# Four modulation blocks of layer 1 leave the weave of the scans and join the two behind the token transposes

## The chip, the cores and the metric

The kernel runs on one core of one Trainium2 chip. The metric is the device time of one execution in microseconds (us). Two changes in time can be told apart here only when they differ by more than about 0.2%, which is 2.8 us.

## The reference

Two consecutive layers of a diffusion trunk work on 384 tokens of width 1024, all in 32-bit floats: 128 context tokens and 256 latent tokens. Layer 0 mixes tokens with a gated linear recurrence (the scans) beside a long convolution, layer 1 with two kinds of attention. Each layer ends in a mixture of 16 experts. Every sub-layer is normalised and then shifted, scaled and gated by vectors that come from a conditioning vector:

```
def adaln(cvec, w, b):
    m = jax.nn.silu(cvec) @ w + b              # w: (1024, 6*1024), once for context, once for latent
    m = m.reshape(cvec.shape[:-1] + (1, 6, D_MODEL))
    return [m[..., i, :] for i in range(6)]

for l in range(DEPTH):                         # DEPTH = 2, w_mod[l] is 24 MB
    m_ctx, m_lat = adaln(c_ctx, w_mod[l], b_mod[l]), adaln(c, w_mod[l], b_mod[l])
    h = modulate(rms_norm(x, norm1_g[l]), shift=m[0], scale=m[1])
    x = x + m[2] * mixer(h)
    h = modulate(rms_norm(x, norm2_g[l]), shift=m[3], scale=m[4])
    x = x + m[5] * hier_moe(h)                 # top-1 group, then top-2 experts in it
```

Nothing in layer 0 reads a modulation vector of layer 1, so those products may be computed at any time before layer 1 needs them.

## The kernel before

**Blocks.** The weights of the projections and modulations are streamed as blocks of 128x4096 floats (2 MB) through three slots of a buffer `ring` (`load_blocks`, L529). Each `w_mod[l]` makes 12 such blocks, `("mod", l, 0)` to `("mod", l, 11)`. The order of the blocks is the order in which the program uses them (`STREAM`), and block n goes to slot n mod 3. Its load is issued by SyncE (SP), which first waits until the last matmul of block n-3 is done (L533 to L538). SP issues in order: a load that waits holds back all the later ones.

**A modulation step** (`modulation`: L1535 on TensorE, L723 on ScalarE, L985 on VectorE): TensorE runs 8 matmuls of 512 columns with 32 rows of output each (L1542) into a PSUM bank; ScalarE copies the bank to `ada` (L728); TensorE transposes it with 4 small matmuls (L1548); VectorE reduces and adds the bias (L991, L994). TensorE waits for ScalarE between its two parts.

**The order by hand.** `STEPS0` (L113) is one list for layer 0, and all engines walk it. In L120 `scans_with` (L91) mixes the steps of the six scan units (`decays`, `products`, `outputs`, and per tile `square_heads`, `scale_heads`) with a list of fillers: the forget gates `fb`, the projection `g`, modulation blocks, and five of the eight output tiles of `("out", 0, 1)`. It divides the length of the whole filler list by the number of gaps (L103), so a shorter list puts less into each gap. `decays` is TensorE, then exponentials on ScalarE (L922 to L926), then scaling on VectorE (L1114 to L1121). `products` is L1788 and L1794 on TensorE, then the states on VectorE (L1150). `outputs` is L1816 and L1819. `square_heads` is a chain on ScalarE (L935 to L939) and one product on VectorE (L1413), and `scale_heads` starts with 4 transposes (L1905) that wait for it.

**Behind the scans** come the output projection (L1872), the second norm (L1556), the routing logits (L1590, L1595), 24 transposes of the tokens (L1601), and then, in layer 0 only, `LATE_MODS` (L124). On VectorE these late modulations stand in the middle of `route`: the first half of the routing goes before them, and the second half stands behind them. After it come `cum` (L1609 to L1611), the gather of the tokens (L1629), four broadcasts (L1651), and the loop over pairs of experts, which begins with the gate matmuls (L1667).

**The first expert blocks.** `load_experts` (L543) runs on SP after all the blocks of the layer. A pair of experts needs six blocks of 2 MB: gate, up and down for side 0, which use the slots of `ring`, and the same for side 1, which use a second buffer in `arena`. SP issues first the side-0 block whose slot frees first (`load_first(order[0])`), then the three of side 1, then the two others of side 0:

```
order = sorted(range(3), key=lambda kind: STREAM.index(last[kind]))
load_first(order[0])
...
for kind in range(3):
    load(0, kind, 1)
for kind in sorted(order[1:]) if layer == 0 else order[1:]:
    load_first(kind)
```

PSUM banks are handed out in rotation (8 of them) in program order, so a matmul that opens a bank waits for the reader of what stood there eight groups earlier.

Of the kernel before, what the change touches and what calls it, by code (L numbers as in the profile page):

```python
# [2 lines left out]

# [48 lines left out]
MODS = [("mod", layer, b) for layer in range(DEPTH) for b in range(MOD_BLOCKS)]  # L71
# [5 lines left out]
def even_groups(name):  # L77

    return NT if name in ("v", "ff", "fb") else 4


def project(name):
    return [("even", name, j) for j in range(even_groups(name))]


def out_half(layer, half):

    return [("out", layer, half, j) for j in range(KD)]


def scans_with(fillers):  # L91

    stages = [("decays", 0)]
    for u in range(len(UNITS)):

        stages += ([("decays", u + 1)] if u + 1 < len(UNITS) else []) + ([("scale_heads", UNITS[u - 1][1])] if u > 3 else [])
        stages += [("products", u), ("outputs", u)] + ([("square_heads", UNITS[u][1])] if u > 2 else [])
    share = {"decays": 1, "products": 2, "outputs": 1, "square_heads": 0, "scale_heads": 0}
    length = {"even": 4, "out": 2, "mod": 2}
    left = sum(length[f[0]] for f in fillers)  # L100
    gaps = sum(share[stage[0]] for stage in stages)
    steps, fillers, owed = [], list(fillers), 0.0
    per_gap = left / gaps  # L103
    for stage in stages:
        steps.append(stage)
        owed += per_gap * share[stage[0]]
        while fillers and owed >= length[fillers[0][0]] / 2:
            owed -= length[fillers[0][0]]
            steps.append(fillers.pop(0))
    return steps + fillers  # L110
# [6 lines left out]
    *project("hy2"), *MODS[8:10],  # L117
    *project("q"), ("zt",), ("even", "v", 0), ("dft",), ("even", "v", 1), ("even", "v", 2), *MODS[10:11], ("inv",),
    *project("ff"), *MODS[11:13],
    *scans_with(project("fb") + MODS[13:15] + project("g") + MODS[15:22] + out_half(0, 1)[:5]),  # L120
    *out_half(0, 1)[5:7], ("scale_heads", UNITS[-1][1]), out_half(0, 1)[7], *out_half(0, 0),
]

LATE_MODS = MODS[22:]  # L124


ODD_COLUMN = {"qc": 0, "kv": 1, "qd": 2, "kd": 3, "vd": 4}
# [47 lines left out]
def block_of(step):  # L175
    return step if step[0] == "mod" else step[:3] if step[0] == "out" else step[:2]


BLOCKS = [list(dict.fromkeys(block_of(step) for step in steps if step[0] in ("mod", "even", "odd", "out"))) for steps in STEPS]
BLOCKS[0] += LATE_MODS  # L180
STREAM = BLOCKS[0] + BLOCKS[1]
# [66 lines left out]
def groups_of(layer, step):  # L248

    kind, u = step[0], step[-1]  # L250
    if kind == "attend":
        return ([("S", u, m) for m in maps(u)] if u < len(ATTN) else []) + (
            [("PT", u - 2)] if 2 <= u < len(ATTN) + 2 else []) + ([("O", u - 3)] if u >= 3 else [])
    if kind == "mod":
        return [("ada", *step[1:]), ("adt", *step[1:])]
    if kind in ("decays", "products", "outputs"):
        return [("scan", u, g) for g in SCAN_GROUPS[kind]]
    if kind == "square_heads":
        return [] if layer == 0 else [("heads", u)]
    if kind == "scale_heads":  # L260
        return [("ot", u)] if layer == 0 else []
    return {
        "sum1": [("norm1", 0)], "hf3": [("hf3", i, half) for i in range(NT) for half in range(2)], "apply1": [],
        "G": [("G", g) for g in range(len(FILTER_DFT))], "zt": [("zt", i) for i in range(NT)],
        "dft": [(g, s) for s in range(len(SIGNAL_DFT)) for g in ("Ur", "Ui")], "inv": [("inv", ch) for ch in range(4)],
        "rope": [], "sums": [], "lambda": [],
    }.get(kind, [step])


def plan_banks():  # L270

    banks = Banks()
    for layer in range(DEPTH):
# [11 lines left out]
        if layer == 0:  # L285
            for step in LATE_MODS:
                for group in groups_of(0, step):
# [9 lines left out]
def trunk_kernel(nc, params_d, hypar_d, consts_d, hyconst_d, x_d, s0_d, ck_d, cv_d, dk_d, dv_d,  # L297
                 proj_d, moe_d, y_d, state_d, ock_d, ocv_d, odk_d, odv_d):
    banks = plan_banks()
    with ExitStack() as ctx:  # L300
# [107 lines left out]
        def freed(eng, *name):  # L408

            b, n = banks.at[name]  # L410
            eng.wait_ge(bank_free[b], n)
# [263 lines left out]
        def _(act):  # L675
# [47 lines left out]
            def modulation(layer, b):  # L723

                if mods_done[0] >= 2:
                    full(act, "adt", *MOD_ALL[mods_done[0] - 2])
                full(act, "ada", layer, b)
                nc.scalar.activation(ada[:, mods_done[0] % 2, :], bank("ada", layer, b)[:, :], ACT.Copy).then_inc(free_of("ada", layer, b), 1)  # L728
                mods_done[0] += 1

            def experts(layer):
# [13 lines left out]
                if layer == 0:  # L745
                    for step in LATE_MODS:
                        modulation(*step[1:])
# [226 lines left out]
        def _(dve):  # L974
# [10 lines left out]
            def modulation(layer, b):  # L985

                full(dve, "adt", layer, b)
                b_mod = pr("b_mod").rearrange("p (l n) -> p l n", l=DEPTH)[:, layer, 4 * b : 4 * b + 4]
                now = mod[:, layer, 4 * b : 4 * b + 4, :]

                V.tensor_reduce(now, bank("adt", layer, b)[:, :].rearrange("p (n g s) -> p n s g", n=4, g=4)[:, :, 0:2, :],  # L991
                                AX_X, ALU.add).then_inc(free_of("adt", layer, b), 1)
                freed(dve, "adt", layer, b)
                biased = V.tensor_tensor(now, now, b_mod.unsqueeze(2).to_broadcast([P, 4, 2]), ALU.add)  # L994
                which, chunk = b // 6, 4 * b - 24 * (b // 6)
                if KD <= chunk < 2 * KD:

                    link(biased)
                    k = slice(chunk - KD, chunk - KD + 4)
                    gain = (n1, n2)[which][:, layer, k].unsqueeze(2).to_broadcast([P, 4, 2])  # L1000
                    V.scalar_tensor_tensor(gs[:, layer, which, k, :], mod[:, layer, 4 * b : 4 * b + 4, :], 1.0, gain,
                                           ALU.add, ALU.mult).then_inc(mod_ready, 1)
                else:
                    biased.then_inc(mod_ready, 1)
                dve.wait_ge(mod_ready, MOD_ALL.index((layer, b)) + 1)
# [179 lines left out]
            def route(layer):  # L1185
# [38 lines left out]
                if layer == 0:  # L1224
                    for step in LATE_MODS:
                        modulation(*step[1:])
# [293 lines left out]
        def _(pe):  # L1520
# [14 lines left out]
            def modulation(layer, b):  # L1535


                w = loaded(index[("mod", layer, b)])
                ps = open_bank("ada", layer, b)
                for k in range(KD):  # L1540
                    rows = slice(BLK * (k % 4), BLK * (k % 4) + BLK)
                    ins = mm(ps[rows, :], condT[:, k, :], w[:, k, :], start=k < 4, stop=k >= 4)  # L1542
                ins.then_inc(full_of("ada", layer, b), 1)
                n = MOD_ALL.index((layer, b))
                freed(pe, "ada", layer, b)
                ps = open_bank("adt", layer, b)
                for m in range(4):
                    ins = nc.tensor.transpose(ps[:, P * m : P * m + P], ada[:, n % 2, P * m : P * m + P], ident)  # L1548
                ins.then_inc(full_of("adt", layer, b), 1)
# [32 lines left out]
            def experts(layer):  # L1582
# [20 lines left out]
                if layer == 0:  # L1603
                    for step in LATE_MODS:
                        modulation(*step[1:])
# [9 lines left out]
                if layer == 0:  # L1615
                    for step in LATE_MODS:
                        freed(pe, "adt", *step[1:])
# [472 lines left out]
```

## Time and profile before

| | us |
|---|---|
| median of 3 runs (1401.87 to 1404.12) | 1402.37 |
| span of the profiled execution | 1398.8 |
| TensorE matmul busy | 1282.6 (92%) |
| VectorE busy | 520.5 (37%) |
| ScalarE busy | 363.2 (26%) |

The profile gives the span of its execution, from the first to the last instruction. The timed median lies 3.6 us above it, which is the start and end around the span. A time that is worked out on the profile's own clock is therefore a difference against 1398.8, and is carried over to 1402.37.

### The profile page before, as it was taken

What the parts mean: (1) busy time and instruction counts of PE and PEld (TensorE: products, weight loads), DVE (VectorE), ACT (ScalarE), POOL (GpSimd) and SP (SyncE); (2) the same over time, 40 slices, a digit from 0 to 9 for tenths busy, and PEclk for the clock granted to TensorE, in tenths of its full rate; (3) what the DMA queues carried; (4) which work ended last, traced back from release to release, by engine and by line L of the source; (5) the groups of instructions that cost most, each with busy time, mean ns of one, the idle gap of its engine ahead of it and who ended that gap; (6) DMA issues with size and microseconds to landing.
All of it is one profiled execution on the core that took longest, in us unless ns stands there. A gap on an engine that the chain in (4) does not pass through costs nothing.

```text
span 1398.8 us, 16830 instructions
## 1 busy us (share of the span) xinstructions
PE 1282.6 (92%) x6124; PEld 677.0 (48%) x6125; DVE 520.5 (37%) x1253; ACT 363.2 (26%) x657; POOL 38.9 (3%) x79
## 2 busy tenths in 40 slices
PE   4899999989896999999999989899886999999997
PEld 1445544555463455444545544455544545555444
DVE  3332042443535233222343255545533233333225
ACT  4221102332223111111111145645631111111110
POOL 0000001010001000000000010000010000000000
PEclk9899999999997999999999999999998999999999
DMA  9544524235628059991649703121070999559181
GB/s 386 236 180 181 210 115 167 112 141 231 259 69 353 1 238 409 411 381 67 293 178 409 313 23 128 61 76 61 1 300 1 382 412 409 237 231 410 78 360 45
DMA packets 22601, 299.10 MB, mean 214 GB/s; under 512 B 2592, under 2 KB 3744, under 8 KB 4640
## 3 DMA queue, kind: packets, MB, share of 16 engines
q1 hardware_dynamic: 21744, 295.94, 51.7%
q0 software_dynamic: 816, 2.62, 0.6%
q8 instruction: 25, 0.41, 0.1%
q14 instruction: 16, 0.13, 0.0%
HBM read 295.67 MB, written 2.88 MB: 213 GB/s over the span
## 4 chain that ended last, share of the span: by engine, by line
PE 81%; DVE 9%; ACT 5%; issue 3%; DMA 1%; DVEq 0%; ACTq 0%
PE bank L1667 21%; PE bank L1686 11%; PE bank L1579 10%; PE bank L1629 9%; PE bank L1571 8%; PE bank L1872 6%; DVE cT L1321 3%; PE bank L1542 2%; PE bank L1639 2%; PE bank L1556 2%; PE bank L1794 2%; DMA ring<-in_proj 1%; PE bank L1548 1%; PE bank L1640 1%; PE bank L1729 1%
## 5 line engine op out<-in xcount | busy, mean ns | idle before, releaser
L1667 PE MATMUL bank<-ring,arena 128*64 128x512 f32 x672 | 294.1, 596 | 13.5 <-issue 12.8
L1667 PE MATMUL bank<-arena 128*64 128x512 f32 x672 | 294.6, 597 | 0.0
L1667 PEld LDWEIGHTS bank<-ring,arena 128*64 128x64 f32 x672 | 90.8, 137 | 183.0 <-issue 182.4
L1579 PE MATMUL bank<-ring,hT 128*128 128x512 f32 x384 | 171.8, 603 | 4.3 <-ACT hT L704 4.3
L1686 PE MATMUL bank<-ring,arena 128*64 128x512 f32 x336 | 148.7, 595 | 0.0
L1686 PE MATMUL bank<-arena 128*64 128x512 f32 x336 | 148.7, 595 | 0.0
L1629 PE MATMUL bank<-arena,hT 128*128 128x128 f32 x1104 | 133.3, 281 | 11.2 <-DVE arena L1291 11.2
L1629 PEld LDWEIGHTS bank<-arena,hT 128*128 128x128 f32 x1104 | 128.9, 196 | 28.4 <-issue 28.4
L1314 DVE TENSOR_TENSOR arena<-bank,arena 128x512 f32<-128x512 f32 x21 | 14.5, 691 | 293.0 <-PE bank L1667 293.0
L1579 PEld LDWEIGHTS bank<-ring,hT 128*128 128x128 f32 x384 | 73.1, 194 | 91.6 <-issue 90.6
L1571 PE MATMUL bank<-hT,ring 128*128 128x384 f32 x320 | 107.7, 497 | 4.3 <-ACT hT L704 2.5
L1667 PEld LDWEIGHTS bank<-arena 128*64 128x64 f32 x672 | 90.7, 137 | 0.0
L1321 DVE TENSOR_TENSOR cT<-bank,cT 128x512 f32<-128x512 f32 x126 | 86.9, 690 | 6.5
L1686 PEld LDWEIGHTS bank<-ring,arena 128*64 128x64 f32 x336 | 44.3, 137 | 91.7 <-issue 91.7
L1872 PE MATMUL bank<-cT,ring 128*128 128x384 f32 x256 | 85.4, 490 | 0.0
L1571 PEld LDWEIGHTS bank<-hT,ring 128*128 128x128 f32 x320 | 61.8, 194 | 48.3 <-issue 6.3
L786 ACT ACTIVATE high<-bank,arena 128x512 fp32r<-128x512 f32 x42 | 28.9, 688 | 158.0 <-PE bank L1686 158.0
L774 ACT ACT_TABLE_LOAD x21 | 26.9, 1283 | 152.3 <-PE bank L1667 152.3
L1639 PE MATMUL bank<-high,owner 128*128 128x512 f32 x138 | 62.3, 452 | 3.1 <-ACT arena L758 1.7
L1872 PEld LDWEIGHTS bank<-cT,ring 128*128 128x128 f32 x256 | 48.5, 192 | 32.5 <-issue 1.5
L758 ACT ACTIVATE arena<-bank 128x512 f32<-128x512 f32 x46 | 27.5, 597 | 118.4 <-PE bank L1629 118.4
L1640 PE MATMUL bank<-low,owner 128*128 128x512 f32 x138 | 54.5, 395 | 0.0
(288 smaller groups left out, 1352.7 us busy)
## 6 DMA issues: line engine op xcount, KB each, us to landing
ring<-in_moe SPq DMA_DIRECT2D x48, 2048.0 KB, 9.5
arena<-in_moe SPq DMA_DIRECT2D x48, 2048.0 KB, 13.9
ring<-in_proj SPq DMA_DIRECT2D x41, 2048.0 KB, 8.7
arena<-in_hyconst SPq DMA_DIRECT2D x1, 2432.0 KB, 15.6
xT<-in_x SPq DMA_DIRECT2D x1, 1536.0 KB, 11.3
out_y<-xT SPq DMA_DIRECT2D x8, 192.0 KB, 1.9
par<-in_params SPq DMA_DIRECT2D x1, 1209.0 KB, 5.5
con<-in_consts SPq DMA_DIRECT2D x1, 935.5 KB, 7.3
```

Source lines behind the costliest of these rows:

```text
L786: nc.scalar.activation(high[:, HALF * half : HALF * half + HALF], psum[half][:, :], ACT.Identity, scale=weight).then_inc(sems["high_ready" ...
L1321: V.tensor_tensor(y[:, t, half], psum[SCATTER_BANK + m % 3][:, :], y[:, t, half], ALU.add).then_inc(sems["summed"], 1)
L1542: ins = mm(ps[rows, :], condT[:, k, :], w[:, k, :], start=k < 4, stop=k >= 4)
L1556: ins = mm(ps[:, 0:T], ones, hT[:, k, :], start=k == 0, stop=k == KD - 1)
L1571: ins = mm(ps[:, 0:T], w[:, k, P * m : P * m + P], src[:, k, :], start=k == 0, stop=k == KD - 1)
L1579: ins = mm(ps[:, :], src[:, k, P * i : P * i + P], w[:, k, :], start=k == 0, stop=k == KD - 1)
L1629: ins = mm(psum[GATHER_BANK + k // 4][:, P * (k % 4) : P * (k % 4) + P], h_rows[:, i, P * k : P * k + P], mo["sel"][:, i, :], start=i == 0 ...
L1639: mm(psum[SCATTER_BANK + m % 3][:, :], owner[:, tokens], high[:, cols], start=True, stop=False)
L1640: mm(psum[SCATTER_BANK + m % 3][:, :], owner[:, tokens], low[:, cols], start=False, stop=True).then_inc(sems["scattered"], 1)
L1667: ins = mm(psum[kind][rows, :], mo["hS"][:, k, rows], w[kind][side].rearrange("p (k n) -> p k n", k=KD)[:, k, :], start=k == 0, stop=k == ...
L1686: ins = mm(psum[half][rows, :], mo["hidT"][:, f, rows], wd[:, f, HALF * half : HALF * half + HALF], start=f == 0, stop=f == NF - 1)
L1872: ins = mm(ps[:, 0:T], w[:, k, P * j : P * j + P], cT[:, 4 * half + k, :], start=k == 0, stop=k == 3)
```

## The change

The list of fillers of the scans loses blocks 6 to 9 of layer 1's modulation (`MODS[18:22]`), and `LATE_MODS` gains them. The other lines of the diff are blank lines at the top, so the changed program's line numbers are 19 lower.

```diff
-    *scans_with(project("fb") + MODS[13:15] + project("g") + MODS[15:22] + out_half(0, 1)[:5]),
+    *scans_with(project("fb") + MODS[13:15] + project("g") + MODS[15:18] + out_half(0, 1)[:5]),
     *out_half(0, 1)[5:7], ("scale_heads", UNITS[-1][1]), out_half(0, 1)[7], *out_half(0, 0),
 ]
 
-LATE_MODS = MODS[22:]
+LATE_MODS = MODS[18:]
```

The order of all later fillers shifts as well, since the list is shorter. TensorE first, around the `decays` of unit 2 (L1772, L1776, L1779 before; L1753, L1757, L1760 now). Before:

```order
71 L1779 MATMUL bank<-arena,con 128x512
72 L1542 MATMUL bank<-ring,condT 32x512 x8
73 L1548 MATMUL bank<-con,ada 128x128 x4
74 L1788 MATMUL bank<-arena 128x128 x4
75 L1794 MATMUL bank<-arena 128x512 x4
76 L1542 MATMUL bank<-ring,condT 32x512 x8
77 L1548 MATMUL bank<-con,ada 128x128 x4
78 L1571 MATMUL bank<-hT,ring 128x384 x8
```

Now:

```order
71 L1760 MATMUL bank<-arena,con 128x512
72 L1769 MATMUL bank<-arena 128x128 x4
73 L1775 MATMUL bank<-arena 128x512 x4
74 L1523 MATMUL bank<-ring,condT 32x512 x8
75 L1529 MATMUL bank<-con,ada 128x128 x4
76 L1523 MATMUL bank<-ring,condT 32x512 x8
77 L1529 MATMUL bank<-con,ada 128x128 x4
78 L1797 MATMUL bank<-arena 32x128 x4
```

The products of unit 1 now follow the decays directly, and two modulations stand together behind them.

TensorE again, between the outputs of unit 4 (L1816, L1819 before; L1797, L1800 now) and the transposes of `scale_heads` of tile 2 (L1905 before, L1886 now). Before:

```order
142 L1816 MATMUL bank<-arena 32x128 x4
143 L1819 MATMUL bank<-arena 32x128 x4
144 L1872 MATMUL bank<-cT,ring 128x384 x8
145 L1905 MATMUL bank<-con,cT 128x128 x4
146 L1788 MATMUL bank<-arena 128x128 x4
```

Now:

```order
135 L1797 MATMUL bank<-arena 32x128 x4
136 L1800 MATMUL bank<-arena 32x128 x4
137 L1853 MATMUL bank<-cT,ring 128x384 x4
138 L1886 MATMUL bank<-con,cT 128x128 x4
139 L1769 MATMUL bank<-arena 128x128 x4
```

One output tile (4 matmuls) stands in front of the transposes instead of two.

Third, TensorE behind the token transposes (L1601 before, L1582 now). Before:

```order
163 L1601 MATMUL bank<-con,hT 128x128 x24
164 L1542 MATMUL bank<-ring,condT 32x512 x8
165 L1548 MATMUL bank<-con,ada 128x128 x4
166 L1542 MATMUL bank<-ring,condT 32x512 x8
167 L1548 MATMUL bank<-con,ada 128x128 x4
168 L1609 MATMUL bank<-arena,con 128x48
```

Now, from the second half of the first modulation on:

```order
158 L1529 MATMUL bank<-con,ada 128x128 x4
159 L1523 MATMUL bank<-ring,condT 32x512 x8
160 L1529 MATMUL bank<-con,ada 128x128 x4
161 L1523 MATMUL bank<-ring,condT 32x512 x8
162 L1529 MATMUL bank<-con,ada 128x128 x4
163 L1523 MATMUL bank<-ring,condT 32x512 x8
164 L1529 MATMUL bank<-con,ada 128x128 x4
165 L1523 MATMUL bank<-ring,condT 32x512 x8
166 L1529 MATMUL bank<-con,ada 128x128 x4
167 L1523 MATMUL bank<-ring,condT 32x512 x8
168 L1529 MATMUL bank<-con,ada 128x128 x4
169 L1590 MATMUL bank<-arena,con 128x48
```

Six modulations stand there instead of two. In `STREAM` the last eight blocks of layer 0 were mod 6, 7, 8, 9, `out 1`, `out 0`, mod 10, 11, and are now `out 1`, `out 0`, mod 6 to 11. By the rule of block n-3, the load of mod 9 now waits for mod 6's matmuls, that of mod 10 for mod 7's and that of mod 11 for mod 8's, all three in the late stretch; the first expert block (up, side 0) waits for mod 9's matmuls, and the gate block of side 0 for mod 11's.

## Rows read from the trace of the kernel before

**Rows 1.** The page: span, and shares of the chain that ended last.

```profile
span 1398.8 us, 16830 instructions
PE 81%; DVE 9%; ACT 5%; issue 3%; DMA 1%; DVEq 0%; ACTq 0%
```

**Rows 2.** Timeline of TensorE: start, us, engine, line, operation [idle before <-releaser].

```profile
277.93 1.92 PE L1542 MATMUL bank<-ring,condT 128*32 128x512 f32 x16
282.70 0.66 PE L1548 MATMUL bank<-con,ada 128*128 128x128 f32 x4 [2.85 <-ACT ada L728]
...
284.09 5.29 PE L1794 MATMUL bank<-arena 128*128 128x512 f32 x8
...
308.82 3.60 PE L1794 MATMUL bank<-arena 128*128 128x512 f32 x8
```

**Rows 3.** Timeline of TensorE, later in the weave.

```profile
343.56 0.62 PE L1542 MATMUL bank<-ring,condT 128*32 128x512 f32 x1
...
346.93 1.89 PE L1772 MATMUL bank<-con,arena 128*128 128x256 f32 x8
...
350.05 1.92 PE L1542 MATMUL bank<-ring,condT 128*32 128x512 f32 x16
...
353.84 0.60 PE L1905 MATMUL bank<-con,cT 128*128 128x128 f32 x4
...
358.70 1.92 PE L1542 MATMUL bank<-ring,condT 128*32 128x512 f32 x16
...
365.27 0.42 PE L1816 MATMUL bank<-arena 128*32 128x128 f32 x8
...
367.15 5.43 PE L1872 MATMUL bank<-cT,ring 128*128 128x384 f32 x16
374.01 0.66 PE L1905 MATMUL bank<-con,cT 128*128 128x128 f32 x4 [1.43 <-DVE cT L1413]
```

**Rows 4.** Timeline of ScalarE, first and last row of `square_heads` of tile 2.

```profile
368.13 0.31 ACT L935 ACTIVATE arena<-cT 128x128 f32<-128x128 f32 x1 [3.50 <-DVE cT L1172]
...
372.33 0.20 ACT L939 ACTIVATE arena<-arena 128x4 f32<-128x4 f32 x1
```

**Rows 5.** Timeline of TensorE behind the token transposes.

```profile
435.79 1.92 PE L1542 MATMUL bank<-ring,condT 128*32 128x512 f32 x16
439.57 0.66 PE L1548 MATMUL bank<-con,ada 128*128 128x128 f32 x4 [1.85 <-ACT ada L728]
440.16 2.78 PE L1542 MATMUL bank<-ring,condT 128*32 128x512 f32 x16
443.70 1.12 PE L1548 MATMUL bank<-con,ada 128*128 128x128 f32 x4 [0.76 <-ACT ada L728]
...
464.40 0.61 PE L1667 MATMUL bank<-ring,arena 128*64 128x512 f32 x1 [3.14 <-issue]
```

**Rows 6.** SP's loads of the first expert pair: 417:420, then 440:446.

```profile
L549 SPq DMA_DIRECT2D arena<-in_moe x3: 328/432/531, 418.2 to 419.0; - x3
L549 SPq DMA_DIRECT2D ring<-in_moe x1: 327/327/327, 417.7 to 417.7; - x1
...
DMA to landing us min/median/max: 7.7/14.4/21.1
...
L549 SPq DMA_DIRECT2D ring<-in_moe x2: 327/379/431, 443.0 to 443.4; - x2
...
DMA to landing us min/median/max: 7.4/9.6/11.9
```

**Rows 7.** Windows: busy time of PE, PEld, DVE, ACT, POOL, granted clock, DMA.

```profile
441.00:445.00 4.00, 3.24 (x19) 1.46 (x11) 0.08 (x1) 0.79 (x3) 0.00 (x0) 0.51 0.29 66
...
284.20:287.60 3.40, 3.40 (x6) 1.34 (x6) 1.35 (x4) 0.00 (x0) 0.00 (x0) 0.52 0.71 294
```

**Rows 8.** Timeline of TensorE near the start, one modulation.

```profile
34.33 3.14 PE L1542 MATMUL bank<-ring,condT 128*32 128x512 f32 x16
38.22 1.12 PE L1548 MATMUL bank<-con,ada 128*128 128x128 f32 x4 [0.76 <-ACT ada L728]
```

## The prediction

> **What bounds the kernel now.** I read the page's chain of waits first: TensorE is 81% of it, VectorE 9%, ScalarE 5%, DMA 1% [rows 1]. TensorE sets the time nearly everywhere, so a moved step counts by what TensorE does or waits in its place. Then I read TensorE's timeline of the two stretches that the change touches, the weave of the scans and the stretch from the token transposes to the first gate matmul, and asked of each gap who ended it. In the weave TensorE hardly waits: its waits are for ScalarE's copies inside modulations [rows 2] and 1.43 us for the head norm of tile 2 [rows 3]. The late stretch is the opposite: from 435.79, the first late modulation, to 464.40, the first gate matmul, there are 28.6 us [rows 5], of which the two late modulations are 9.0 (to 443.70 + 1.12 = 444.82), and the other 19.6 are the rest of the routing, the gather, the broadcasts and the entry of the loop. Last I read SP's loads, since the moved steps bring 2 MB each. The first four expert blocks are issued at 417.7 to 419.0, and land 7.7 us after the first issue, at 425.4, and 21.1 us after the last, at 440.1: three more blocks in 14.7 us, so 4.9 us for one when the queue is full, and some 7.6 us from issue for one alone. The gate and down blocks of side 0 are issued at 443.0 and 443.4 and land at 450.4 and 455.3 [rows 6], some 14 us before the gate matmuls want the gate block. That slack is what the change spends.
>
> **Term 1: what the weave gives back.** Mod 6, mod 7, and mod 8 with 9 occupy TensorE from 343.56 to 346.93, from 350.05 to 353.84 and from 358.70 to 365.27: 3.4 + 3.8 + 6.6 = 13.7 us [rows 3]. One in steady state costs 6.57 / 2 = 3.3.
>
> **Term 2: the new order at unit 1.** Mod 1 stood right behind the decays of unit 2, where ScalarE is busy with logarithms and exponentials, so its transposes waited 2.85 us and it took 277.93 to about 283.3, 5.4 us [rows 2]. Now the products of unit 1 stand there. Their inputs were scaled long before (that scaling belongs to the decays of unit 1), so they start at once, and mod 1 comes when ScalarE is free, at 3.3: 2.1 us less. The four 512-column products at 284.09 also took 5.29 us, against 3.60 for the same four at 308.82 [rows 2], because the clock was 0.52 in 284.2 to 287.6 [rows 7], right behind the wait. Without the wait I take 3.60: 1.7 us less. Together 3.8. Bounds: nothing, if ScalarE stalls mod 1 again, and 3.8.
>
> **Term 3: cover that is lost.** Between the outputs of unit 4 and the transposes of `scale_heads` of tile 2 runs a chain: the add on VectorE, the squares, logarithm and exponential on ScalarE from 368.13 to 372.53 [rows 4], a product on VectorE. It ended 6.9 us behind the outputs (367.15 to 374.01), and two output tiles covered 5.4 of that [rows 3]. With one tile fewer in front, VectorE is no longer held up by that tile's additions, so the chain takes about 5.8, and one tile (2.6) covers it: a wait of 3.2 instead of 1.4, 1.8 us more. Mod 4 now stands behind the last decays, as mod 7 did, and inherits its longer wait for ScalarE: 0.6. The clock: the 2.85 us wait was followed by half clock [rows 2, 7], so a 3.2 us wait will most likely be too, on the four products of unit 5: 1.7 us, as in term 2. Bounds 0 and 1.7, since the 1.43 us wait at 374.01 shows nothing that costs. Sum of the loss: 4.1. Replaying the rest of the weave step by step with these durations I find the other steps ready: products need a scaling that is two decays old, each chain of states has a projection tile or a modulation beside it, and the exponentials have a whole unit's time.
>
> The weave therefore ends 13.7 + 3.8 - 4.1 = 13.4 us earlier. Bounds 11 and 15.
>
> **Term 4: the late stretch.** I count from x, the start of its first modulation. Mod 6, 7 and 8 are loaded long before: their loads wait for mod 5, for `out 1` and for `out 0`, and `out 0`'s last matmul released the expert load at 417.7 [rows 6], 18.1 us before x. Mod 6's matmuls end at x + 1.9, and its transposes wait for ScalarE as before (1.85 us, behind the copies of the transposed tokens). Mod 7 starts at x + 4.4 and ends at x + 9.0 [rows 5]. The clock is at 0.51 there [rows 7]. At half clock a modulation takes 34.33 to 39.34, 5.0 us [rows 8], so mod 8 is done at x + 14.0, and its matmuls at x + 12.4.
>
> SP's queue decides what follows:
> - mod 9 is issued at x + 1.9 and lands at x + 9.5, before it is wanted;
> - mod 10 is issued at x + 7.2 (mod 7's matmuls end) and lands at x + 14.8;
> - mod 11 is issued at x + 12.4 and lands at x + 20.0;
> - then five blocks follow back to back: up of side 0 (issued when mod 9's matmuls end, about x + 16), gate, up and down of side 1, gate of side 0. The last lands at x + 20.0 + 5 x 4.9 = x + 44.5.
>
> Before, the first four of these eight went out at 417.7 and ran under the norm and the routing. Now they stand in SP's order behind the loads of mod 9 to 11.
>
> TensorE's own path: mod 9 and 10 at 3.3 to 5.0, then mod 11, whose block is there at x + 20.0 and which takes 3.3 to 5.0, so it ends at about x + 25; I take x + 25.6 for one more stretch at half clock. Behind it stand the same 19.6 us as before, since VectorE's second half of the routing waits for the last modulation: x + 45.2. The two paths nearly tie. The gate matmuls start at x + 45.2 instead of x + 28.6: 16.6 us more. Bounds: 15.5 (mod 11 at full clock, the queue at x + 44.1), and 20 if all modulations run at half clock (rival A). The down block of side 0 lands at x + 49.4, under the gate and up matmuls, so it costs nothing; if that cover were gone it would be 4.9.
>
> VectorE and ScalarE gain nothing and lose nothing: their parts of the four modulations are under 1 us each and move with them. In the loop no load order changes, layer 1 has the same slots and the same loads, and DMA idles at the loop's start. A later start of the loop is a plain shift.
>
> **Sum.** 16.6 - 13.4 = +3.2 us. On the profile's clock 1398.8 becomes 1402.0, and with the 3.6 us that lie around the span 1405.6.
>
> **The Trainium skill** speaks against this change in one place: "TensorE: Matmul & The Clock Gate", section "HAM oscillation — how this bites in real kernels", says that short bursts of matmuls separated by waits for transfers fall back to the low clock and start cold each time. The trace agrees so far as the modulations near the start, which stand between loads, took 5.0 us [rows 8] where those in the weave took 3.3 [rows 3]. By that rule each of the late modulations costs 5.0, which is rival A.
>
> **Rivals.**
>
> A. The late modulations all run at half clock (1.2 GHz). For it: the clock there was 0.51 with two of them [rows 7]. Against: TensorE recovered in between elsewhere, and here the transfers do not starve it until mod 11. Then four modulations follow mod 7 at 5.0 each, the last ends at x + 29.0, and the gate starts at x + 48.6: 20.0 - 13.4 = +6.6, so 1409.0.
>
> B. Not slower. Mechanism: no half clock behind the tile-2 wait in the weave (1.7 back, gain 15.1), and full clock through the late modulations, so that both paths end early: TensorE's at x + 20 + 3.3 + 19.6 = x + 42.9, the queue's at x + 44.1 (mod 11 issued 0.5 us sooner). Cost 15.5, and if the 3.4 us of half clock at the loop's start also goes, 13.8. That gives +0.4 to -1.3: 1402 or a little less. It decides for "faster" only if the blocks come faster than one in 4.9 us, or if TensorE needs less than the 19.6 us behind the last modulation; by more than 2.8 us I see no row for it.
>
> C. The weave runs dry: with fewer fillers in each gap TensorE waits on ScalarE's exponentials or on the states at two or three more places, of the size of the 2.85 us wait [rows 2]. For it: the whole weave was filled at a rate that left almost no waits. Against: the replay above. It would give 13.4 - 5 = 8 us back and +8: 1410.
>
> D. The change does less than it says, because the slack of 14 us before the gate block hides the four blocks' transfers. Against: 3 more loads, then five queued expert blocks, are 8 x 4.9 = 39 us of queue in a stretch of 28.6. It would leave only TensorE's 4 x 3.3 = 13.2 us, thus 0: 1402.4.
>
> **How the numbers follow.** The forecast has 0.55, A 0.15, B 0.13, C 0.10, D 0.07. A measurement of this kernel can tell 0.2%, 2.8 us, from no change. Of the forecast's 0.55, with a spread of about 1.5 us around +3.2, 0.32 is above +2.8 and 0.23 within. A and C are slower. B is 0.08 within and 0.05 faster, D 0.05 within and 0.02 faster. Slower 0.57, within 0.36, faster 0.07. The range for 8 in 10 goes from 1401.0, in B, to 1411.0, above C.
>
> **What the changed profile would show.** The end of `out 0`, now at the 417.7 of [rows 6], comes 13 to 14 us earlier, no ScalarE wait near 278, a wait of about 3 us at the transposes of tile 2. From the first late modulation to the first gate matmul about 45 us, with DMA at its full rate from just behind mod 6 until the down block has landed; modulations of 3.3 to 5.0 us each. The gate matmuls' wait ends by a DMA, or within a microsecond of it. The forecast is wrong if the gate starts under x + 42 or above x + 50, or if `out 0` ends less than 11 us earlier.

## The result and the profile after

The change makes the kernel slower: the median is 1403.74 us (20 runs) against 1399.24 us before (20 runs). The ratio is 1.0034, 95% interval 1.0021 to 1.0047, so +4.8 us, from +2.9 to +6.6. The three runs shown ahead of the prediction (median 1402.37) were on the slow side of this kernel, whose runs go from 1393.4 to 1404.4 us. So ratios and differences are compared here, and no single times.

The chain of waits on the page after has a new member. DMA was 1% of it [rows 1] and is 4% now:

```profile
span 1399.7 us, 16836 instructions
PE 80%; DVE 9%; ACT 5%; DMA 4%; issue 2%; DVEq 0%; ACTq 0%
```

TensorE's timeline at unit 1, which answers to [rows 2]. The columns are start, duration, engine, line and operation, and in brackets the idle time before it and its releaser:

```profile
277.66 1.05 PE L1769 MATMUL bank<-arena 128*128 128x128 f32 x8
278.55 3.60 PE L1775 MATMUL bank<-arena 128*128 128x512 f32 x8
282.08 1.92 PE L1523 MATMUL bank<-ring,condT 128*32 128x512 f32 x16
284.78 0.65 PE L1529 MATMUL bank<-con,ada 128*128 128x128 f32 x4 [0.78 <-ACT ada L709]
```

The products start right behind the decays, and mod 1's wait for ScalarE is 0.78 us instead of 2.85. The same timeline at the head norm of tile 2, which answers to the end of [rows 3]:

```profile
353.32 2.85 PE L1853 MATMUL bank<-cT,ring 128*128 128x384 f32 x8
359.44 0.66 PE L1886 MATMUL bank<-con,cT 128*128 128x128 f32 x4 [3.27 <-DVE cT L1394]
359.93 1.78 PE L1769 MATMUL bank<-arena 128*128 128x128 f32 x8
361.50 4.58 PE L1775 MATMUL bank<-arena 128*128 128x512 f32 x8
```

The wait in front of the transposes is 3.27 us instead of 1.43, and what follows runs in part at half clock: 4.58 us for four products that took 3.60 at 278.55.

The late stretch, which answers to [rows 5]:

```profile
422.90 1.92 PE L1523 MATMUL bank<-ring,condT 128*32 128x512 f32 x16
426.68 0.66 PE L1529 MATMUL bank<-con,ada 128*128 128x128 f32 x4 [1.86 <-ACT ada L709]
427.27 1.92 PE L1523 MATMUL bank<-ring,condT 128*32 128x512 f32 x16
...
430.56 1.92 PE L1523 MATMUL bank<-ring,condT 128*32 128x512 f32 x16
...
433.85 1.92 PE L1523 MATMUL bank<-ring,condT 128*32 128x512 f32 x16
...
438.59 3.58 PE L1523 MATMUL bank<-ring,condT 128*32 128x512 f32 x16 [1.38 <-DMA ring<-in_proj]
442.96 0.66 PE L1529 MATMUL bank<-con,ada 128*128 128x128 f32 x4 [0.79 <-ACT ada L709]
443.55 1.92 PE L1523 MATMUL bank<-ring,condT 128*32 128x512 f32 x16
...
461.39 2.75 PE L1632 MATMUL bank<-arena,con 128*128 128x384 f32 x8
469.25 1.05 PE L1648 MATMUL bank<-ring,arena 128*64 128x512 f32 x1 [5.12 <-DMA ring<-in_moe]
```

The first modulation takes 4.4 us, and from mod 7 on they follow each other every 3.3 us until mod 10, which waits 1.38 us for its block. The first gate matmul waits 5.12 us, and a DMA ends that wait; before it was 3.14 us of issue, the entry of the loop. The chain of waits in this stretch (start, us, what) shows how far back the DMA reaches:

```profile
427.34 1.90 PE bank L1523 x16
429.24 0.02 issue
429.25 9.29 DMA ring<-in_proj
...
443.62 1.90 PE bank L1523 x16
445.51 0.02 issue
445.53 23.48 DMA ring<-in_moe
469.01 0.24 issue
469.25 5.78 PE bank L1648 x18
```

Mod 11's matmuls end at 445.51 and release the load of the gate block of side 0, which needs 23.5 us from there, since four expert blocks are in the queue before it. In [rows 6] the same load took 7.4 us. SP's loads in 424:434 (mod 9 to 11) and in 434:450 (the six expert blocks):

```profile
L519 SPq DMA_DIRECT2D ring<-in_proj x3: 328/328/328, 424.9 to 432.5; - x3
...
DMA to landing us min/median/max: 7.6/9.3/10.9
...
L530 SPq DMA_DIRECT2D ring<-in_moe x3: 328/328/432, 435.8 to 445.9; - x3
L530 SPq DMA_DIRECT2D arena<-in_moe x3: 328/437/454, 436.3 to 437.2; - x3
...
DMA to landing us min/median/max: 12.5/23.0/28.0
```

Asked one by one, the loads land at 432.5, 438.5 and 443.4 (mod 9 to 11), 448.3 (up), 453.2, 459.2 and 464.1 (side 1), and 469.0 (gate).

| us | before | after | difference |
|---|---|---|---|
| decays of unit 2 to first late modulation (274.81 to 435.79; 274.63 to 422.90) | 160.98 | 148.27 | -12.7 |
| first late modulation to first gate matmul (435.79 to 464.40; 422.90 to 469.25) | 28.61 | 46.35 | +17.7 |
| sum | 189.59 | 194.62 | +5.0 |

The sum agrees with the timed difference. The spans of the two profiles, 1398.8 and 1399.7, do not. Their mean clocks are 0.974 and 0.980, so the profile before seems to have more half clock in it elsewhere.

### The profile page after: what moved, and what is told of

Same layout as the page of the kernel before. It is cut to its first block, busy times and chain, and to the rows that moved or that the text cites. A ratio compares the mean times of both kernels' runs of the same rounds, so it can differ in the third digit from the quotient of the medians.

```text
span 1399.7 us, 16836 instructions
## 1 busy us (share of the span) xinstructions
PE 1278.1 (91%) x6124; PEld 673.0 (48%) x6125; DVE 520.4 (37%) x1253; ACT 365.0 (26%) x658; POOL 39.9 (3%) x79
## 4 chain that ended last, share of the span: by engine, by line
PE 80%; DVE 9%; ACT 5%; DMA 4%; issue 2%; DVEq 0%; ACTq 0%
PE bank L1648 21%; PE bank L1667 11%; PE bank L1560 10%; PE bank L1610 9%; PE bank L1552 8%; PE bank L1853 5%; DVE cT L1302 3%; DMA ring<-in_proj 2%; DMA ring<-in_moe 2%; PE bank L1620 2%; PE bank L1537 2%; PE bank L1523 2%; PE bank L1775 2%; PE bank L1621 1%; PE bank L1710 1%
## 5 line engine op out<-in xcount | busy, mean ns | idle before, releaser
L1667 PEld LDWEIGHTS bank<-ring,arena 128*64 128x64 f32 x336 | 44.3, 137 | 91.6 <-issue 91.6
```

What stands on the lines that cost most here:

```text
L1667: ins = mm(psum[half][rows, :], mo["hidT"][:, f, rows], wd[:, f, HALF * half : HALF * half + HALF], start=f == 0, stop=f == NF - 1)
```

## The experiments

Two theories stood against each other for the late stretch. Q: the order of SP's loads sets its end. P: TensorE's own path does. "Timed" below is the ratio to the kernel before, timed beside it, with its 95% interval; the us behind it are worked out from the ratio. "Late stretch" is from the first late modulation to the first gate matmul in the profiled run. In the rows the line numbers are those of each kernel.

**e1: the expert blocks of side 1 before the loads of mod 9 to 11.**

```diff
-            load_blocks(0, LAYER_BLOCKS[0])
+            load_blocks(0, LAYER_BLOCKS[0], leave=3)
+            load_side1(0)
+            load_blocks(0, LAYER_BLOCKS[0], skip=LAYER_BLOCKS[0] - 3)
...
```

`load_side1` waits for the mixed features and then issues the three blocks of side 1; `leave` and `skip` are new arguments that leave out the last three blocks of the layer, or all the others.

> The changed kernel, but SP issues the three expert blocks of side 1 before the loads of mod 9, 10 and 11 instead of behind them (they wait only for the mixed features, as before). Theory Q (the end of the late stretch is set by SP's queue, in which the gate block of side 0 is the eighth block of 2 MB): with three blocks fewer behind mod 9 the gate block lands some 15 us earlier and ends nothing any more; the first gate matmul then comes when TensorE's own path is through, at about x + 44 instead of x + 46.3, so 2.3 us less than the changed kernel, about +2.5 us against the kernel before. Theory P (TensorE's own path, four modulations and the routing behind them, sets the end and the loads only nearly tie): no gain, +4.7 us as in the changed kernel. Under both the weave is that of the changed kernel.

Timed 1.0019 (1.0001 to 1.0038), +2.7 us. By the ratios it is 2.1 us under the changed kernel, as Q expects, but the two intervals overlap, so this run alone does not decide. The wait at the gate matmul is no longer for a DMA:

```profile
438.63 1.92 PE L1531 MATMUL bank<-ring,condT 128*32 128x512 f32 x16 [1.37 <-DMA ring<-in_proj]
...
443.53 3.44 PE L1531 MATMUL bank<-ring,condT 128*32 128x512 f32 x16 [1.55 <-DMA ring<-in_proj]
...
468.59 0.61 PE L1656 MATMUL bank<-ring,arena 128*64 128x512 f32 x1 [3.08 <-issue]
```

Its late stretch was 47.1 us here, longer than the changed kernel's 46.35 and three more than the x + 44 expected, so the profile does not show the gain. Two modulations ran at half clock (mod 7 took 3.41 us in its matmuls and mod 11 3.44), and mod 11 waits 1.55 us for its load as well. The loads of mod 9 to 11 are thus a cost of their own that e1 leaves in.

**e2: mod 9 to 11 loaded with 8 columns. e6: e1 and e2 together.**

```diff
-                    sp.dma_start(ring[:, s, :], proj_d[n]).then_inc(slot_loaded[s], 16)
+                    cols = 8 if LAYER_BLOCKS[0] - 3 <= n < LAYER_BLOCKS[0] else KD * HALF
+                    sp.dma_start(ring[:, s, 0:cols], proj_d[n][:, 0:cols]).then_inc(slot_loaded[s], 16)
```

Both leave most of mod 9 to 11 unloaded, so these three blocks of modulations come out wrong; every wait and every order stays.

> The changed kernel, but the loads of the last three blocks of layer 0 (mod 9, 10, 11) bring 8 columns instead of 4096; their matmuls read what the slots hold, so three blocks of layer 1's modulation are computed from wrong weights. Every wait, semaphore and order stays; only 6 MB leave SP's queue. Theory Q: mod 10 no longer waits (1.4 us), the five expert blocks start at about x + 13 and the gate block lands at x + 40 to 41, under TensorE's path, which is at about x + 42: the gate matmul comes 4.4 us earlier than in the changed kernel, +0.4 us against the kernel before. Theory P: only the 1.4 us of mod 10's wait go, +3.3 us against before.

> The changed kernel with both edits to SP's loads: the expert blocks of side 1 issued before the loads of mod 9, 10 and 11, and these three at 8 columns instead of 4096 (so those three blocks of modulation are computed from wrong weights). No queue is left in front of the gate block. What remains is TensorE's own path through six modulations and the routing. Theory Q (queue and path share the cost): the gate matmul comes at x + 41.3 to 42.5, with no DMA wait, 4 to 5 us earlier than in the changed kernel, so about 0 to +0.8 us against the kernel before, and one to two us under the kernel that has the small loads alone, whose gate matmul still waited for a block (4.34 us, ended by a DMA). Theory P (path alone): the same time as with the small loads alone, about +1.3 us.

e2 was timed at 1.0009 (0.9991 to 1.0027), +1.3 us, and its late stretch is 42.7 us; e6 at 1.0007 (0.9990 to 1.0024), +1.0 us, with 41.45 us. The first gate matmul, first in e2 and then in e6:

```profile
464.13 1.08 PE L1649 MATMUL bank<-ring,arena 128*64 128x512 f32 x1 [4.34 <-DMA ring<-in_moe]
```

```profile
462.37 0.61 PE L1657 MATMUL bank<-ring,arena 128*64 128x512 f32 x1 [3.08 <-issue]
```

In e2 a block still ends the wait: I had expected the gate block at x + 40 to 41, and it landed at x + 42.5, since the first expert block could leave only at x + 14.3, behind mod 9's matmuls. With both edits no DMA is left, and the stretch is 41.45 us, the 28.6 of before and 12.8 for four modulations (4 x 3.3 = 13.2). Theory P is wrong: the stretch grew by 17.7 us in the changed kernel and by 12.8 without the queue. Of the difference, 46.35 - 41.45 = 4.9, the waits for blocks are 3.4: 1.38 at mod 10, and 5.12 - 3.08 = 2.04 at the gate matmul. Nearly all the rest is half clock: 8.42 us against 7.29 in the gather, and 3.58 against 3.32 in the one slow modulation. By the ratios, changed kernel to e6, the queue costs 3.8 us.

**e3: the kernel before, with mod 1 behind the products of unit 1.**

```diff
+STEPS0.remove(MODS[13])
+STEPS0.insert(STEPS0.index(("products", 1)) + 1, MODS[13])
```

> The kernel before with one step moved: mod 1 of layer 1 stands behind the products of unit 1 instead of in front of them; mod 6 to 9 stay in the weave. It isolates term 2 of the prediction. Theory: mod 1 no longer waits 2.85 us for ScalarE, and the half clock behind that wait does not come, so unit 1's four products take 3.6 us instead of 5.3: 3.8 us less than the kernel before, ratio 0.9973. Rival: ScalarE or VectorE is simply late by then, and TensorE waits as long one or two steps further on: no change.

Timed 0.9984 (0.9967 to 1.0001), -2.2 us; the stretch up to the first late modulation is 158.02 us against 160.98. The wait is gone (0.78 us at 284.04), but the rival is right in part: two modulations on, TensorE waits 0.57 us for VectorE's states (L1152), which it did not before. The interval just reaches no change. The gain is nearer to the wait alone (2.1) than to the wait with the half clock (3.8). Against the second profile of the kernel before (e10), where the stretch is 159.95 us, it is 1.9.

**e5: the changed kernel, with two output tiles again behind the outputs of unit 4.**

```diff
+STEPS0.remove(("out", 0, 1, 0))
+STEPS0.insert(STEPS0.index(("outputs", 4)) + 1, ("out", 0, 1, 0))
```

> The changed kernel with one step moved: the first tile of `out 1` stands behind the outputs of unit 4 instead of in front of them, so two tiles again cover the chain of the head norm of tile 2. It tests term 3 of the prediction (cover lost in the weave). Theory: TensorE's wait in front of the transposes, 3.27 us in the changed kernel's profile, falls to about 1.4 us or less, and the half clock behind it (products of unit 5 at 4.58 us instead of 3.60, and their first four at 1.78 instead of 1.06) goes too: 1.8 + 1.7 = 3.5 us less than the changed kernel, about +1.2 us against the kernel before. Rival: the loads decide, since SP's queue ends at a time counted from the late stretch's start, which shifts as a whole; then the same 3.5 us come, too. What would speak against both is a gain under 1 us: the wait then only moves.

```profile
358.46 0.66 PE L1888 MATMUL bank<-con,cT 128*128 128x128 f32 x4 [1.44 <-DVE cT L1396]
358.96 1.06 PE L1771 MATMUL bank<-arena 128*128 128x128 f32 x8
359.85 3.60 PE L1777 MATMUL bank<-arena 128*128 128x512 f32 x8
```

The wait is 1.44 us and the half clock is gone, both as expected. Timed 1.0020 (1.0001 to 1.0038), +2.8 us, which is 2.0 under the changed kernel and not 3.5. The profile has about the same gain, 146.08 us from the decays to the first late modulation against 148.27, and shows what is missing: the outputs of unit 4 are due 2.7 us sooner and wait 0.65 us for VectorE's states, which the tile had covered, and the routing logits ran in part at half clock (5.34 us instead of 4.70).

**e7: one block moved instead of four** (`MODS[15:21]` and `MODS[21:]`).

> Only one block (mod 9) moves from the weave to behind the token transposes; the filler list is MODS[15:21]. SP's loads of the late blocks then all wait for early steps, and only the expert blocks queue behind mod 9's matmuls. Theory (the cost of a moved block is its own 3.3 us behind the transposes less the 3.3 us in the weave; what is left is lost cover and the queue): the weave loses 3.3 us of work, but the first tile of `out 1` already stands in front of the outputs of unit 4, so the wait of about 3.2 us and perhaps the half clock of term 3 come in (1.8 to 3.5 us), while term 2's gain does not, since mod 1 stays in front of the products of unit 1. The queue's last gate block lands at x + 30, under TensorE's x + 32. Sum +1.8 to +3.5 us against the kernel before, ratio 1.002. Rival (each moved block costs a quarter of the whole, through the queue): +1.2 us, with a DMA wait at the gate matmul.

Timed 1.0003 (0.9984 to 1.0021), +0.4 us: under both expectations, though both lie in the interval or at its edge. The cover is lost as foreseen (3.26 us in front of the transposes), and the gate matmul does not wait for a DMA, so the rival's reason is wrong. The profiled execution is 5.6 us longer from the decays to the gate matmul (34.0 us of it the late stretch) with two late modulations at half clock; it was the second longest of its 12 runs (1403.4; they go from 1395.9 to 1404.3). Whether one block costs nothing or 2 us stays open.

**e10, e11: second profiles of the kernel before and of the changed kernel.**

> The kernel before, unchanged, once more for a second profile. Times of this kernel go from 1393 to 1404 us, and the shorter ones have the higher mean clock. Theory: the late stretch (first late modulation to first gate matmul, 28.6 us in the first profile) changes from run to run by what stretches of half clock fall on it, by 1 to 3 us either way, with no change in the waits. Rival: the stretches of half clock lie at the same instructions each time, and the stretch takes 28.6 us again within 0.3.

> The changed kernel, unchanged, once more for a second profile. Theory Q: the gate matmul's wait is ended by a DMA again, and the late stretch takes 46.3 us within about 1 us, because the queue and not the clock sets its end; where half clock delays a modulation, the loads behind it are delayed too. Theory P: the stretch varies with the clock by 2 to 4 us and its last wait is not for a DMA.

The kernel before once more, first at unit 1, then in the late stretch:

```profile
280.83 0.66 PE L1548 MATMUL bank<-con,ada 128*128 128x128 f32 x4 [2.85 <-ACT ada L728]
...
282.22 3.60 PE L1794 MATMUL bank<-arena 128*128 128x512 f32 x8
...
437.26 1.92 PE L1542 MATMUL bank<-ring,condT 128*32 128x512 f32 x16
...
446.85 8.53 PE L1629 MATMUL bank<-arena,hT 128*128 128x128 f32 x48 [5.66 <-DVE arena L1291]
...
461.04 0.61 PE L1667 MATMUL bank<-ring,arena 128*64 128x512 f32 x1 [3.08 <-issue]
```

The waits are the same to 0.1 us (those inside modulations, at unit 1 and in the late stretch), but the half clock fell elsewhere. The products of unit 1 take 3.60 us behind the same 2.85 us wait (5.29 in [rows 2]); mod 11's matmuls take 1.92 us (2.78 in [rows 5]), and the gather 8.53 instead of 7.11. So the waits belong to the program, and at these places the half clock belongs to the execution. It moved single instructions by 1 to 2 us, but the stretch only by 0.5, to 28.15 us. In e3, whose late stretch is the same program, it was 30.18, so the 1 to 3 us of the theory stand. A longer wait behaved otherwise, as the next profile shows.

The changed kernel once more, first at the head norm of tile 2:

```profile
359.90 1.11 PE L1886 MATMUL bank<-con,cT 128*128 128x128 f32 x4 [3.26 <-DVE cT L1394]
360.80 1.91 PE L1769 MATMUL bank<-arena 128*128 128x128 f32 x8
...
427.43 3.44 PE L1523 MATMUL bank<-ring,condT 128*32 128x512 f32 x16
...
443.46 1.92 PE L1523 MATMUL bank<-ring,condT 128*32 128x512 f32 x16 [1.31 <-DMA ring<-in_proj]
...
469.18 1.08 PE L1648 MATMUL bank<-ring,arena 128*64 128x512 f32 x1 [5.39 <-DMA ring<-in_moe]
```

Behind the wait of 3.26 us the clock is low again. So it is in all six profiles that have this wait (3.25 to 3.27 us: the changed kernel twice, e1, e2, e6 and e7): from the transposes to the next output tile they take 6.2 to 6.5 us, and the six profiles with a wait of 1.43 or 1.44 us there take 4.8.

In the late stretch mod 7 ran at half clock this time and mod 10 did not, and it was mod 11 that waited for its block (1.31 us). Yet the gate matmul comes 46.1 us behind the first modulation, as before, and waits for its block again. That is Q's mark. From the decays of unit 2 to the gate matmul the two second profiles take 188.1 and 194.0 us, a difference of 5.9 where the first two had 5.0.

**e9: e1 and e5 together.**

> The changed kernel with two repairs together: the expert blocks of side 1 issued before the loads of mod 9, 10 and 11, and the first tile of `out 1` behind the outputs of unit 4. Alone they gave 2.1 and 2.0 us by the medians. Theory (lost cover and SP's queue are separate terms): they add, and the kernel stands at about +0.7 us against the kernel before, 4 us under the changed kernel. Rival (both work on the same wait at the gate matmul): together no more than one of them, about +2.5 us.

Timed 1.0005 (0.9991 to 1.0020), +0.7 us, the expected value, though the interval reaches +2.8 and so does not exclude the rival. The profile speaks for the sum, since each repair shows in its own stretch: 145.4 us in the weave against 148.3, and 44.6 in the late stretch against 46.35. With both the changed kernel cannot be told from the kernel before. The late stretch still has 1.70 and 1.54 us of waits for the blocks of mod 10 and 11.

**e4 and e8: versions faster than both.** e4 has e3's edit and puts mod 10 into TensorE's wait of 4.3 us in the second norm:

```diff
+GAP_MODS = MODS[22:23]
+LATE_MODS = MODS[23:]
...
             norm(0, 1)
+            for step in GAP_MODS:
+                modulation(*step[1:])
             experts(0)
```

This stands so on TensorE and on VectorE; on ScalarE the modulation goes between the norm's sums and its shifts.

> The kernel of the reordered mod 1 (above), and in addition mod 10 stands between the second norm's matmuls and the routing logits, where TensorE waits 4.3 us for ScalarE and VectorE; only mod 11 stays behind the token transposes. Theory: mod 10's 3.3 us fit into that wait, its copy on ScalarE (0.6 us) into ScalarE's own wait of 0.7 us for VectorE, so the logits start when they did, and the late stretch is 4.6 us shorter: with term 2 8.4 us less than the kernel before, ratio 0.994. Rival: the copy stands in ScalarE's chain and pushes all its ten scalings by 0.6 us, and the shorter stretch shows the next wait, VectorE's first half of the routing, which ends 439.4 in the profile before: then the gain of this part is some 3.5 us, and the whole about 7 us.

Timed 0.9928 (0.9907 to 0.9949), -10.1 us, and its late stretch is 24.15 us. TensorE between the norm's matmuls and the routing logits:

```profile
418.30 1.92 PE L1554 MATMUL bank<-ring,condT 128*32 128x512 f32 x16
421.37 0.66 PE L1560 MATMUL bank<-con,ada 128*128 128x128 f32 x4 [1.14 <-ACT ada L735]
422.64 4.68 PE L1602 MATMUL bank<-hT,par 128*32 128x384 f32 x16 [0.62 <-ACT hT L711]
```

The logits start 9.6 us behind the start of the norm's matmuls (413.05 to 422.64), as in the kernel before: the block is free here. From the decays of unit 2 to the gate matmul e4 takes 182.19 us, 7.4 less than the first profile of the kernel before and 5.9 less than the second; the rest of the 10.1 is not explained by these rows, though 7.4 lies inside the interval (7.1 to 13.0). e8 adds to e4 that a modulation's transposes stand one TensorE step later:

```diff
...
+        if step[0] in ("mod", "even", "out", "decays", "products", "outputs", "inv", "G"):
+            if pending:
+                out.append(pending)
+            pending = ("modt", *step[1:]) if step[0] == "mod" else None
...
```

> The kernel with mod 1 behind the products of unit 1 and mod 10 in the wait of the second norm, and in addition the transposes of each of the 18 modulations behind the first apply step and before the second norm stand one step later: behind the next step that has work on TensorE, so that ScalarE's copy runs under it. Theory: the wait of 0.78 us or more inside each such modulation goes, 18 x 0.8 = 14 us, less where the next step waits for the same engines: 8 to 14 us less than 1389.4 us, ratio about 0.985 against the kernel before. Rival: the waits are only moved, since loads of 2 MB at 4.9 us each or ScalarE and VectorE bound those stretches: under 3 us of gain.

Timed 0.9892 (0.9866 to 0.9918), -15.1 us, the fastest kernel here (the medians are 1382.63 and 1399.28). Over e4 that is 5 us by the ratios and 7 by the medians instead of 8 to 14. From 45 to 413 us TensorE's waits for the copies of modulations fall from 16.4 us in e4 to 0.6, but its waits for loads rise from 1.7 to 9.3:

```profile
118.92 7.05 PE L1603 MATMUL bank<-hT,ring 128*128 128x384 f32 x16 [3.55 <-DMA ring<-in_proj]
...
149.34 7.12 PE L1603 MATMUL bank<-hT,ring 128*128 128x384 f32 x16 [3.29 <-DMA ring<-in_proj]
```

In e4 the same two projections waited 0.79 and 0.95 us. The rival was half right: the loads are late once TensorE runs faster. Whether a fourth slot would help was not tried.

## Why the prediction was right

It forecast +3.2 us, and the measured difference is +4.8 (2.9 to 6.6). The mechanism held in its main parts: a weave that ends some 13 us earlier, and a late stretch longer by more than that, in which the transfers set the end. The number came near in part by luck, since the sum used the wrong one of two nearly equal paths (term 4). The 3.6 us that I put around the span were not that either: a run of 1401.57 us has a span of 1399.7, so 1.9 lie around it and the rest is the difference between executions. Both kernels got the same 3.6, so the difference of +3.2 does not depend on it.

**Term 1 and the sum of the weave.** 13.4 us were predicted and 12.7 measured. Most of the 0.7 is a wait of 0.58 us for the states at the outputs of unit 1, where the replay step by step had found every step ready.

**Term 2.** The wait fell as said, by 2.1 us, of which the new wait of 0.58 us for the states takes back a part. I counted 1.7 us of half clock to it because the profile showed half clock right behind it. It is there in two of the three profiles that have this wait (5.29 us for the four products, 5.27 in e7) and not in the third (3.60 in e10). So 1.5 us are sure and 1.7 come in some executions; e3's -2.2 lies between.

**Term 3.** Predicted: a wait of 3.2 us, with 1.7 of half clock behind it, and mod 4 inheriting mod 7's longer wait. Measured: 3.27 us in front of the transposes, then 1.78 + 4.58 us where 1.06 + 3.60 had been, which is 1.7, and mod 4's transposes waited 1.39 us. Here the half clock came in all six profiles, so this price, unlike that of term 2, held each time. e5 gives back 2.0 us for it.

**Term 4, the size that was off.** 16.6 us were predicted and 17.7 measured. TensorE's path and the queue nearly tied in the sum, x + 45.2 against x + 44.5, and I took TensorE's. In the trace the queue sets the end. TensorE's path would have ended at about x + 44.3 (the last broadcasts are done at 464.1, and the entry of the loop takes 3.1 where nothing else is waited for), and the gate block landed at x + 46.1. The last modulation ended at x + 24.0 instead of x + 25.6, because mod 11 ran at full clock.

The queue has two errors. Each load of mod 9 to 11 was given 7.6 us of its own, but they overlap: mod 10 took 9.3 us from issue to landing and mod 11 10.9. Mod 8 ran at full clock, so mod 11's load went out at x + 9.6 instead of x + 12.4, and landed at x + 20.5 where I had 20.0. That this landing fits is luck. From it to the gate's there are 25.6 us for five blocks, where I had 24.5. The 4.9 us for one block was right: five of the last six gaps between landings are 4.9, and the sixth, from 453.2 to 459.2, is 6.0. In that gap, and in none of the five others, the trace has a packet of instructions beside the loads (queue and kind: packets, MB, share of 16 engines):

```profile
q1 hardware_dynamic: 170, 2.52, 98.7%
q8 instruction: 1, 0.02, 1.1%
```

Its 1.1% of 16 engines over 6.0 us are 1.06 us of one engine (an estimate from this row), about what the gap has more, if the last part of a block comes over that engine. The second profile of the changed kernel and e2 have the same pair, gaps of 5.9 and 6.1 us with one such packet; in e1 and e5 a packet passed in a gap of 4.9. So that the packet causes the gap is argued, not shown.

Windows of 5 us from 435 to 450 show 433 GB/s, which is 4.8 us for 2.10 MB. The Trainium skill, "DMA: Bandwidth & Descriptors", section "Where 436 GB/s comes from", gives 435 GB/s as the ceiling of the ports, and the trace agrees: in those windows the queue ran at that ceiling. The same section of the Trainium skill says that for transfers between HBM and SBUF the HBM side, about 358 GB/s, is the limit. These loads come from HBM at 433 GB/s, so with this one core at work that did not hold.

**The rivals.** A (all late modulations at half clock) did not come: in each profile of the changed kernel one of the six took over 3.4 us in its matmuls and the others 1.92. The Trainium skill's rule on bursts between transfers, on which it leaned, held only in part: of seven modulations that had waited 1.3 to 1.7 us for their block (changed kernel twice, e1, e5, e9), four ran at half clock, in whole or in part, and three at full clock. The row that I set beside that rule does not bear on it. In front of the modulation of [rows 8] TensorE had waited for ScalarE, not for a transfer:

```profile
33.74 0.66 PE L1548 MATMUL bank<-con,ada 128*128 128x128 f32 x4 [2.38 <-ACT ada L728]
```

B would have needed the blocks to land sooner, and full clock behind the wait at tile 2, where the half clock came each time. C found no wait beyond those of term 3, apart from the 0.58 us at the outputs of unit 1. D is refuted by the 5.12 us that the gate matmul waits for its block, and by e6: the transfers were not hidden.

**What it comes to.** The loss in the weave's cover and the gain of its new order nearly cancel, and TensorE pays about as much for the four modulations behind the token transposes (12.8 us, e6) as the weave gives back (12.7). What is left as the slowdown is the three loads that wait for late steps, and the expert loads that SP holds behind them: 3.8 of the 4.8 us by e6, whose own interval goes from -1.4 to +3.4 us.

## What to carry to other kernels

When a step is moved in a program that streams its operands through few slots, follow its load too: which earlier step releases it, and what stands behind it in the issuing queue. Loads for the next stage that went out early can be held back by a load that waits for a late step, at no place that the timeline of the compute engines shows. And a moved step pays where TensorE waits anyway: the same modulation cost 3.3 us behind the transposes and nothing inside the second norm.

## What the runs showed of the hardware that I had not expected

The same program takes 1393.4 to 1404.4 us, and this goes with the mean granted clock. In 29 runs of the kernel before, those with a clock of 0.980 or more took 1393.4 to 1395.5 us, and the two at 0.971 took 1404.0 and 1404.4 us. The two profiles of it (e10 and the first) show the same waits with half clock at other instructions. How sure the half clock is differs from wait to wait: behind 3.25 to 3.27 us in front of the transposes it came six times of six, behind 2.85 us at unit 1 twice of three, behind 1.43 or 1.44 us in front of the transposes never in six. A price read from an instruction behind a short wait has to be asked of a second profile before it is put into a sum, and two kernels that differ by 0.3% need the medians of many runs.
